# TensorE's program for 16 experts: from an unrolled sequence to a hardware loop

## The diff under test

TensorE's loop over experts is no longer written out when the program is built. It goes through the same helper as the other engines: expert 0, a hardware loop over experts 1 to 14, expert 15. The body, the matmuls and their order are the same. In the loop the expert's number is a register, and so the counts of all waits that hold it are computed from that register.

```diff
                         if last:
                             down(e, STEPS - 1, False)
 
-                    for e in range(E):
-                        body(e, e == 0, e == E - 1)
+                    experts(pe, body)
```

## The computation

```python
def ec_moe(h, w_router, w_gate, w_up, w_down):
    b, n, d = h.shape
    t = b * n
    ht = h.reshape(t, d)
    aff = jax.nn.softmax(ht.astype(jnp.float32) @ w_router.astype(jnp.float32), axis=-1)
    cap = EC_CAPACITY_FACTOR * t // N_EXPERTS
    gates, idx = lax.top_k(aff.T, cap)
    xs = ht[idx]
    a = jnp.einsum('ecd,edf->ecf', xs, w_gate)
    u = jnp.einsum('ecd,edf->ecf', xs, w_up)
    y = jnp.einsum('ecf,efd->ecd', jax.nn.silu(a) * u, w_down) * gates[..., None].astype(h.dtype)
    out = jnp.zeros((t, d), h.dtype).at[idx.reshape(-1)].add(y.reshape(-1, d))
    return out.reshape(b, n, d)
```

## Where the time went without the edit

| quantity | value |
|---|---|
| median of 3 runs | 3260.83 us (3260.57 to 3262.27) |
| the profiled execution: time, span | 3260.57 us, 3258.7 us |
| TensorE matmul (PE) busy | 3081.5 us, 95% of the span, 19191 instructions |
| TensorE weight loads (PEld) busy | 2674.9 us, 82% |
| VectorE (DVE), ScalarE (ACT), GpSimd (POOL) busy | 1959.3 us, 1656.2 us, 352.0 us |
| DMA | 667.92 MB, 205 GB/s on average |
| of it for instructions | 2.29 MB on one queue, 0.20 MB on another |
| mean granted TensorE clock | 0.970 |

### One profiled run, no edit

The page is one execution under the profiler, slowest core; times in us unless marked ns, Lnnn a source line. Parts: engine busy times, 40 slices in busy tenths (PEclk is TensorE's granted clock), DMA queues, the critical chain, the costliest instruction groups (busy, mean ns, idle before and its releaser), DMA issues. The chain is left out here.

```text
span 3258.7 us, 49906 instructions
## 1 busy us (share of the span) xinstructions
PE 3081.5 (95%) x19191; PEld 2674.9 (82%) x19191; DVE 1959.3 (60%) x2803; ACT 1656.2 (51%) x2622; POOL 352.0 (11%) x448
## 2 busy tenths in 40 slices
PE   8999998989399999999999999999999999999993
PEld 2699997677388888888888888888888888888883
DVE  1333432132677676777767676777767676777763
ACT  2222321133366666665656565656666666565652
POOL 1233331022200000000000000000000000000002
PEclk9999999999699999999999999999999999999997
DMA  8311102053477785858687776968677686868773
GB/s 320 123 36 38 32 21 65 32 195 122 158 238 239 255 265 198 287 197 298 222 278 239 247 254 202 299 202 294 222 260 261 219 282 199 287 215 277 241 234 144
DMA packets 483286, 667.92 MB, mean 205 GB/s; under 512 B 14689, under 2 KB 418993, under 8 KB 480050
## 3 DMA queue, kind: packets, MB, share of 16 engines
q1 hardware_dynamic: 476978, 644.45, 58.8%
q0 software_dynamic: 6144, 20.98, 2.5%
HBM read 633.39 MB, written 31.98 MB: 204 GB/s over the span
## 5 line engine op out<-in xcount | busy, mean ns | idle before, releaser
L1401 PE MATMUL psU<-X,wU_hi 128*128 128x320 f32 x2816 | 743.0, 347 | 0.0
L1401 PE MATMUL psG<-X,wG_hi 128*128 128x320 f32 x2816 | 737.7, 345 | 2.5 <-DVE X L1528 2.5
L1403 PE MATMUL psG<-X,wG_lo 128*128 128x160 f32 x2816 | 668.5, 237 | 0.0
L1403 PE MATMUL psU<-X,wU_lo 128*128 128x160 f32 x2816 | 667.3, 237 | 0.0
L1401 PEld LDWEIGHTS psG<-X,wG_hi 128*128 128x128 f32 x2816 | 530.1, 188 | 24.0 <-issue 2.6
L1403 PEld LDWEIGHTS psG<-X,wG_lo 128*128 128x128 f32 x2816 | 539.0, 191 | 7.7
L1403 PEld LDWEIGHTS psU<-X,wU_lo 128*128 128x128 f32 x2816 | 537.9, 191 | 0.0
L1401 PEld LDWEIGHTS psU<-X,wU_hi 128*128 128x128 f32 x2816 | 528.6, 188 | 0.0
L1202 DVE TENSOR_TENSOR wG_lo<-rawW,wG_hi 128x1024 fp32r<-128x1024 f32 x350 | 412.7, 1220 | 72.9 <-ACT wG_hi L1208 72.9
L1202 DVE TENSOR_TENSOR wD_lo<-rawW,wD_hi 128x1024 fp32r<-128x1024 f32 x352 | 415.4, 1221 | 67.6 <-ACT wD_hi L1208 67.6
L1202 DVE TENSOR_TENSOR wU_lo<-rawW,wU_hi 128x1024 fp32r<-128x1024 f32 x350 | 412.8, 1221 | 0.0
(11 more groups left out here) (233 smaller groups left out, 3971.2 us busy)
## 6 DMA issues: line engine op xcount, KB each, us to landing
rawW<-in_w_gate SPq DMA_DIRECT2D x176, 1024.0 KB, 8.6
rawW<-in_w_up SPq DMA_DIRECT2D x176, 1024.0 KB, 11.0
rawW<-in_w_down SPq DMA_DIRECT2D x176, 1024.0 KB, 5.1
wm<-in_w_mod SPq DMA_DIRECT2D x24, 1024.0 KB, 5.1
raw<-in_w_in SPq DMA_DIRECT2D x32, 192.0 KB, 2.5
rawc<-catT SPq DMA_DIRECT2D x10, 512.0 KB, 6.1
acc<-x SPq DMA_DIRECT2D x10, 512.0 KB, 2.7
xn<-xn SPq DMA_DIRECT2D x10, 512.0 KB, 4.1
```

What stands on the lines that cost most here:

```text
L1401: pe.matmul(out[:, f, 0:2 * C], hi, X[:, k, :], start=(k == 0), stop=False, skip_group_check=True)
L1403: mm = pe.matmul(out[:, f, 0:C], lo, X[:, k, 0:C], start=False, stop=(k == NK - 1), skip_group_check=True)
```

## Expected

The prediction took TensorE's matmuls, unchanged by the edit, to bound the expert stage. It added the low end of 1.4 to 3.5 us for 14 edges, 3260.8 + 1.4 = about 3262 us, with a range of 3259.5 to 3269 us.

## On the chip

Run time went up by 3.4%.

The kernel with the loop took 3372.15 us (median of 4 runs, 3367.64 to 3374.14) against 3260.7 us before (median of 4): 1.0341 times as long, with a 95% interval of 1.0323 to 1.0359. The profiled span is 3364.2 us, 105.5 us longer than before.

What follows compares the result with a forecast made beforehand.

Steps and rivals of the forecast that it cites:

- TensorE is the limit in the expert stage: Expert stage: TensorE busy for all 146.00 us between 1024 and 1170 us, so only fewer or faster matmuls could gain time.
- The two groups of matmuls that the prediction called the costliest of this stage: Expert stage, over all 16 experts: these two TensorE groups were said to have waited once each, for 2.5 and 2.9 us.
- The waits on register values would be hidden: Rolled experts, about 9 waits in each of 154 steps: register operations hidden because the sequencer runs ahead of the array.
- The named way to slower: Dense expert stream: each register operation shows, 9 x 154 x 0.05 us = 69 us, giving 3330 us; chance of slower 0.18.
- An edge would cost at most 0.25 us: Each expert-loop edge on TensorE: at most 0.25 us, taken from head-loop edges whose first matmul was 0.21, 0.23 and 0 us late.
- the term of 1.4 to 3.5 us for all edges: TensorE's expert loop: 14 edges at 0.1 to 0.25 us each, together 1.4 to 3.5 us added.
- The shorter program would bring nothing: TensorE's program length: no idle time hangs on it, so removing it gains nothing; chance of faster 0.03.

## Looking back

### Why the prediction was wrong: the loop's body did not stay on the engine

The main cause: TensorE's expert body, 1942 instructions, is too long to be kept on the engine, so at each of the 13 edges (the branches back from one expert to the next) its first instructions are fetched again by DMA, in packets of 16 KB. A branch takes 7.0 us, TensorE stands still twice, and some matmuls behind that run at the lower clock. An edge so costs 7.65 to 8.39 us, and the 13 together 106.2 us, against the 105.5 us by which the span grew. With gate and up in one matmul of 480 columns for each two of 320 and 160 columns, a pass has 1238 instructions for as many columns (the low parts of these weights are left out). Then no packet was fetched from pass to pass, and the kernel with the loop took 3032.2 us, and the written-out form 3029.2 us: 3 us apart instead of 111 us.

Point by point:

- TensorE is the limit in the expert stage and every stop of it shows in the time. This held: 72.2 us of stops and 33.7 us of slower matmuls make 105.9 us, and the span grew by 105.5 us. The two groups of matmuls that the prediction called the costliest of this stage are in fact its second and fifth; the three others show no wait at all, so the reading stands.
- The waits on register values would be hidden. This held: inside a pass TensorE was busy for 144.00 of 144 us, and with 1238 instructions a pass an expert took 131.01 us with the waits on register values as without. The named way to slower, register operations that show in the dense stream (3330 us), was not what happened; the loss sits at the edges alone.
- An edge would cost at most 0.25 us, as in the kernel's loop over retention heads, "of a similar length". This is the step that failed. The head body has 1327 recorded instructions, the expert body 1942, and between the two lies the length that the engine keeps. The head loop's branches took 0.2 us, and not one packet of TensorE's code came over the two branches back; the expert loop fetches 10 packets in every pass. With waits added until the head body had 1970 instructions, its branches took 3.3 us and a pass fetched 10 packets. The price of an edge was taken from a loop that had stayed resident, and the term of 1.4 to 3.5 us for all edges was 106 us. (It counted 14 edges; the last only leaves the loop and takes 83 ns.)
- The shorter program would bring nothing. This held, and more: the loop did not save code traffic but added to it, 173 packets of 16 KB instead of 140. The written-out program is fetched once, and ahead of need: in the expert stage it shows no stop put down to "issue".

How the first edge comes to 7.85 us: the sequencer reached the branch while the array still had 4.2 us of work, which hid that much of the 7.1 us that this branch took. Then three register operations, two weight loads and one matmul ran before the next packet was missing, for 2.15 us: the loop's first instructions lay at the very end of a packet. With 16 instructions put ahead of the loop that second stop vanished at all 13 edges and the kernel took 3329.6 us. Behind the stops the granted clock was 0.50 for some 4 us, so that a pair of gate matmuls took 0.48 us (1175.08 to 1175.56) and not 0.26 us.

The Trainium skill, "Runtime: NRT & Kernel Launch", section "Instruction fetch mechanics", says that code is refilled in blocks of 16 KiB, that TensorE's instruction memory is 128 KiB or 2048 instructions, and that a taken branch whose target lies outside the current window of two blocks has to wait for a DMA fetch of its block. The trace agrees on the blocks (16 KB a packet, 255 instructions) and on the wait (7.0 us). It does not agree on a window of two: bodies of 1238 and 1327 instructions, about 5 packets, branched back in 0.2 us with no packet fetched, and here the measurement decides. That a body is kept if it has fewer than 2048 instructions does not follow either: 1942 were not, and that body of 7.6 packets fetched 10 in a pass.

What stays open: where between 1327 and 1942 instructions the limit lies, and why the branch takes 7.0 us in the expert stage and 3.3 us in the longer head loop. Both end 1.3 to 1.5 us after the packet has landed, and the packet itself takes some 1 us in both. The difference lies ahead of it: the packet starts 3.9 to 4.8 us behind the start of the branch in the expert stage and 1.0 us behind it in the head loop. During that wait all DMA engines were busy at the first expert edge (a share of 1.10), and 0.28 of their time was taken at the first head edge. That the packet waits behind the weights fits this, but was not tested by itself.

### What to carry to other kernels

Before a long written-out stream is rolled into a hardware loop, count the body's instructions on that engine (a matmul is two in these traces, with its weight load) and look for a loop in the same trace that is at least as long; the instruction queue tells whether it stays resident. The loop that fetched packets in every pass paid some 8 us at each edge on the engine that is the limit, while the straight code was fetched ahead with no stop. If such a loop is needed, make its body shorter first; moving its head past the end of a packet only took away one of two stops (3329.6 us, against 3372.2 us with both).

### What the runs showed of the hardware that was not expected

- A taken branch on TensorE has two prices: 0.2 us with bodies of 1238 and 1327 instructions, and 3.3 and 7.0 us with 1970 and 1942. The dear one ended 1.3 to 1.5 us after a packet of code had landed, at each of the edges looked at.
- Ten packets were fetched in a pass of 7.6 packets' length, and nine when the head of the loop was moved by 16 instructions: the position of the code within its packets changed the time by 42 us without any change in the loop's work.
- Behind a stop of 2.66 us, at the first edge of the moved loop, the matmuls ran at the lower clock (0.52 granted) for over 3 us, after a stretch in which TensorE had been busy without a break.
